# Attention of a hybrid layer: the scores of a head in two 64-row tiles, and the softmax share multiplied in after the values

**Trace summary.** One profiled execution on the slowest core, in us unless ns is written; L12 is line 12 of the kernel. 1 busy time (PEld: TensorE's weight loads), 2 busy tenths in 40 slices (PEclk: granted clock), 3 DMA queues, 4 the chain that ended last, 5 costly groups with the idle time before them and its releaser, 6 DMA issues. The chain is left out here.

```text
span 388.8 us, 6383 instructions; the slowest of 8 cores (383.0 to 388.8 us)
## 1 busy us (share of the span) xinstructions
PE 366.1 (94%) x2586; PEld 315.3 (81%) x2586; DVE 275.3 (71%) x442; ACT 209.7 (54%) x297; POOL 62.8 (16%) x67
## 2 busy tenths in 40 slices
PE   1989999999999999999978999799999999999996
PEld 1778886799899878887875566699999999989995
DVE  1399264659999195499668785507777999998953
ACT  3676124425372572755651654527569888875621
POOL 1000286538500000000103097000000000000000
PEclk9999999999999999999999999959999999999999
DMA  7983014202200510000599913102299999999700
GB/s 179 285 287 88 18 56 116 62 0 82 73 2 0 187 58 0 0 2 1 160 312 335 344 39 137 69 0 74 63 328 328 335 336 326 347 325 337 267 2 30
DMA packets 14207, 58.24 MB, mean 150 GB/s; under 512 B 2617, under 2 KB 4153, under 8 KB 8930
## 3 DMA queue, kind: packets, MB, share of 16 engines
q1 hardware_dynamic: 14178, 57.84, 45.9%
HBM read 56.64 MB, written 1.20 MB: 149 GB/s over the span
## 5 line engine op out<-in xcount | busy, mean ns | idle before, releaser
L1255 DVE TENSOR_TENSOR ff_lo<-ff_raw,ff_hi 128x2048 bf16<-128x2048 f32 x30 | 68.1, 2288 | 5.7 <-ACT ff_hi L798 5.6
L798 ACT CAST ff_hi<-ff_raw 128x2048 fp32r<-128x2048 f32 x30 | 56.8, 1904 | 12.9 <-PE psum L1683 12.0
L1321 PE MATMUL psum<-wa_hi,x_hi 128*128 128x512 f32 x128 | 51.6, 403 | 10.2 <-DVE wa_lo L867 10.2
L1322 PE MATMUL psum<-wa_lo,x_hi 128*128 128x512 f32 x128 | 50.9, 397 | 0.0
L1323 PE MATMUL psum<-wa_hi,x_lo 128*128 128x512 f32 x128 | 50.9, 397 | 0.0
L1680 PE MATMUL psum<-u_s,ff_hi 128*128 128x288 f32 x256 | 49.6, 315 | 0.4 <-DVE ff_lo L1255 0.4
L1680 PE MATMUL psum<-h_s,ff_hi 128*128 128x288 f32 x256 | 42.1, 305 | 0.2 <-DVE h_s L1259 0.2
L1321 PEld LDWEIGHTS psum<-wa_hi,x_hi 128*128 128x128 f32 x128 | 24.5, 191 | 15.8 <-issue 8.5
L1680 PEld LDWEIGHTS psum<-u_s,ff_hi 128*128 128x128 f32 x256 | 36.3, 189 | 0.8 <-DVE ff_lo L1255 0.6
L1680 PEld LDWEIGHTS psum<-h_s,ff_hi 128*128 128x128 f32 x256 | 35.0, 188 | 1.2 <-issue 0.6
L1321 PE MATMUL psum<-x_hi,wb_hi 128*128 128x352 f32 (+1 forms) x96 | 31.6, 329 | 0.0
(11 more groups left out here) (255 smaller groups left out, 729.4 us busy)
## 6 DMA issues: line engine op xcount, KB each, us to landing
ff_raw<-in_wu SPq DMA_DIRECT2D x16, 1024.0 KB, 12.6
ff_raw<-in_wd SPq DMA_DIRECT2D x16, 1024.0 KB, 10.4
wo<-in_wo SPq DMA_DIRECT2D x4, 1024.0 KB, 22.6
x_raw<-in_xt SPq DMA_DIRECT2D x7, 520.0 KB, 11.7
raw<-in_wk SPq DMA_DIRECT2D x8, 256.0 KB, 9.1
raw<-in_wxr SPq DMA_DIRECT2D x8, 256.0 KB, 2.9
raw<-in_wv SPq DMA_DIRECT2D x8, 256.0 KB, 2.6
wq<-in_wq SPq DMA_DIRECT2D x1, 2048.0 KB, 9.3
```

Of the source, the lines that this page charges most:

```text
L798: nc.scalar.copy(ff_hi[i % 4][:], ff_raw[raw_slot(i)][:]).then_inc(ff_rounded, 1)
L1255: nc.vector.tensor_tensor(ff_lo[i % 4][:], ff_raw[raw_slot(i)][:], ff_hi[i % 4][:].bitcast(F32), ALU.subtract).then_inc(ff_split, 1)
L1321: nc.tensor.matmul(out, hi, r_hi, start=first, stop=False)
L1322: nc.tensor.matmul(out, hi, r_lo, start=False, stop=False)
```

**Starting point.**

| what | value |
| --- | --- |
| time, median of 3 runs | 392.26 us (391.23 to 393.01) |
| the profiled execution's own time | 390.57 us |
| its span on the slowest core | 388.8 us |
| TensorE busy, whole span | 366.1 us (94%) |
| TensorE busy, 210 to 245 us (attention) | 33.97 of 35 us, granted clock 1.00 |
| TensorE busy, 245 to 250 us | 3.22 of 5 us, granted clock 1.00 |
| TensorE busy, 255 to 260 us | 5.00 of 5 us, granted clock 0.50 |
| VectorE, ScalarE busy, whole span | 275.3 us, 209.7 us |

**Task.**

```python
# one layer, D_MODEL 1024, 8 heads of 64, SEQ 1024, LRU width 512, D_FF 4096, all float32
h = rms_norm(x, ln1); q, k, v, f, xr, yg = split(h @ w_in)
q, k = rms_norm per head (gains q_gain, k_gain); logf = log_sigmoid(f + b_f); c = cumsum(logf)
s = q . k / 8 + c[t] - c[s], masked where key is later than query
attn = softmax(s) @ v                      # prompt: 1024 keys; stream: 512 past keys + 16
lru_out = gelu(yg) * rg_lru(causal_conv(xr))
x = x + concat(rms_norm(attn) * g_ao, rms_norm(lru_out) * g_lo) @ w_out
y = x + square(relu(rms_norm(x) @ w_up)) @ w_down
```

**Patch.** The keys of positions 512 to 1,023 are stored with the two heads of a pair swapped between the 64-row halves. QZ then holds a head's queries in both halves, with no zeros, and a head's scores are products over 64 rows: one half of TensorE's rows takes keys 0 to 511 and the other half keys 512 to 1,023, in steps of 256, in turn. The probabilities stay unscaled. One over the sum is brought into the layout of the values by a small product with the identity, copied to SBUF by ScalarE, and multiplied onto the pair's values by VectorE. The stream's head keeps its own scaling. The order of ScalarE's and VectorE's work around the heads changes with it: the exponential of head h + 2 follows directly on the copy of head h, for the stream too.

```diff
-def head_queries(first):                       # VectorE
-    for h in range(first, first + H // 2):
-        p, r = h // 2, head_rows(h % 2)
-        scalar_tensor_tensor(QZ[r, h, :], q_n[r, p, 0:P], gqk[r, 0:1], q_rs[r, p, 0:P], mult, mult).then_inc(q_ready, 1)
+def head_queries(half):
+    p = slice(2 * half, 2 * half + 2)
+    for hp in range(2):
+        r = head_rows(hp)
+        for to in (r, head_rows(1 - hp)):
+            last = scalar_tensor_tensor(QZ[to].rearrange(...)[:, p, hp, :], q_n[r, p, 0:P], gqk[r, 0:1], q_rs[r, p, 0:P], mult, mult)
+    last.then_inc(q_ready, 1)

-nc.gpsimd.memset(QZ[:], 0.0)                   # GpSimd
...
-pool.wait_ge(q_ready, H // 2 + 1)
+pool.wait_ge(q_ready, 2)
 (then q_n of the stream is scaled, and QS is filled: qs_ready)

 if h < H:                                      # TensorE, scores(h)
-    for i in range(2):
-        n = slice(i * SPAN, (i + 1) * SPAN)
-        matmul(psum[:, b + i, :], e_row[:, h, :], parts[:, n], start=True, stop=False)
-        if i == 1:
-            matmul(psum[:, b + i, SPAN - P:], ident_b[:], cmask[:], ...)
-        last = matmul(psum[:, b + i, :], QZ[:, h, :], KT[:, h // 2, n], start=False, stop=True)
+    for at in range(0, SPAN, SPAN // 2):
+        for i in range(2):
+            r = head_rows((h + i) % 2)
+            matmul(psum[:, b + i, at:at + SPAN // 2], QZ[r, h, :], KT[r, h // 2, i * SPAN + at:i * SPAN + at + SPAN // 2], ...)
+    matmul(psum[:, b + 1, SPAN - P:], ident_b[:], cmask[:], ...)
+    for i in range(2):
+        last = matmul(psum[:, b + i, :], e_row[:, h, :], parts[:, i * SPAN:(i + 1) * SPAN], start=False, stop=True)

 def turn_probs(h):
-    pe.wait_ge(p_ready, h + 1)
+    pe.wait_ge(*((s_exp, h + 1) if h < H else (p_ready, 1)))

 def pair_values(p):
+    pe.wait_ge(shares_ready, p + 1)
+    for hp in range(2):
+        matmul(psum[head_rows(hp), 6 + p % 2, P:2 * P], rden[:, 2 * p + hp:2 * p + hp + 1].to_broadcast([P, DH]), ident[:], ...)

 # ScalarE
-def pair_out(p):
+def shares_out(p):
     act.wait_ge(pv_done, p + 1)
+    if p >= 2: act.wait_ge(pv_read, p - 1)
-    copy(mix[:, p, 0:P], psum[:, 6 + p % 2, 0:P]).then_inc(pv_read, 1)
+    copy(share_b[:, p % 2, :], psum[:, 6 + p % 2, P:2 * P]).then_inc(shares_copied, 1)
 for h in range(H + 1):
     turned_a(h)
-    if h + 2 < H:
+    if h + 2 <= H:
         softmax_exp(h + 2)
+    if h % 2 == 1:
+        shares_out(h // 2)
     if h == H - 1:
-        softmax_exp(H)
         middle_root(0)
     if h == 1: (gelu)
-    if h % 2 == 1:
-        pair_out(h // 2)
     if h == 6: (square of the recurrent half, mix_squared)

 # VectorE
-def softmax_share(h):  (reciprocal, then probs[:, b, 0:w] * rden -> p_ready)
+def pair_shares(p):    (reciprocal of a pair's two sums -> shares_ready)
+def pair_scaled(p):    (waits for shares_copied; mix[:, p, 0:P] = psum values * share_b -> pv_read)
+def stream_share():    (as softmax_share, for the stream alone)
 for h in range(H + 1):
+    if h % 2 == 1: pair_shares(h // 2)
+    elif h: pair_scaled(h // 2 - 1)
     turned_b(h)
     ...
+    if h + 2 <= H: softmax_top(h + 2)
     if h == H - 1:
-        softmax_top(H)
-    if h + 1 <= H:
-        softmax_share(h + 1)
-    if h == H - 1:
+        stream_share()
         mix_mean(0)
-    if h + 2 < H:
-        softmax_top(h + 2)

 # VectorE, keys of units 4 to 7: two instructions instead of one, the two heads of a pair swapped
```

More of the change, by code:

```diff
@@ L123, in head_rows, with crossed, by_pair @@
     return slice(hp * DH, (hp + 1) * DH)
+def crossed(u):
+    return 4 <= u < PT_N
+def by_pair(x):
+    return x.rearrange("p (a b d) -> p a b d", a=PAIRS, b=2)
 def head_cols(h):
@@ L199, in streaming_step @@
     h_own = sb("h_own", [P, LC, OWN])
-    top, neg_top, den, rden = (sb(n, [P, 2]) for n in ("top", "neg_top", "den", "rden"))
+    top, neg_top = (sb(n, [P, 2]) for n in ("top", "neg_top"))
+    den, rden = (sb(n, [P, H + 1]) for n in ("den", "rden"))
     rs_b = sb("rs_b", [P, TOK])
@@ L298, in streaming_step @@
     u_t = place("u_t", [P, 2, 2, OWN], L + W + 2 * SPLIT_BYTES)
+    share_b = place("share_b", [P, 2, P], L + W + 2 * SPLIT_BYTES)
     assert W + 2 * SPLIT_BYTES + 4 * OWN * 4 <= X - L
@@ L338, in streaming_step @@
     s_done, s_top, s_exp, p_ready = sem("s_done"), sem("s_top"), sem("s_exp"), sem("p_ready")
+    shares_ready, shares_copied = sem("shares_ready"), sem("shares_copied")
     p_turned, pt_a, pt_b, pv_done, pv_read = sem("p_turned"), sem("pt_a"), sem("pt_b"), sem("pv_done"), sem("pv_read")
@@ L529, in _ @@
                 pool.wait_ge(k_ready, u + 1)
-                nc.gpsimd.tensor_tensor(dst[0:r, :].rearrange("p (h d) -> p h d", h=H),
-                                        kn[slot_of_keys(u)][0:r, :].rearrange("p (h d) -> p h d", h=H),
-                                        vecs[0:r, None, V_KROW:V_KROW + DH].to_broadcast([r, H, DH]), ALU.mult).then_inc(k_gained, 1)
+                src = by_pair(kn[slot_of_keys(u)][0:r, :])
+                for hp in range(2):
+                    last = nc.gpsimd.tensor_tensor(by_pair(dst[0:r, :])[:, :, hp, :], src[:, :, 1 - hp if crossed(u) else hp, :],
+                                                   vecs[0:r, None, V_KROW:V_KROW + DH].to_broadcast([r, PAIRS, DH]), ALU.mult)
+                last.then_inc(k_gained, 1)
                 pool.wait_ge(k_gained, u - PT_N + 2)
@@ L773, in softmax_exp @@
                 nc.scalar.activation(probs[:, b, 0:w], psum[:, 2 * b:2 * b + 2, :].rearrange("p a n -> p (a n)")[:, 0:w],
-                                     ACT.Exp, bias=neg_top[:, b:b + 1], accum_out=den[:, b:b + 1]).then_inc(s_exp, 1)
+                                     ACT.Exp, bias=neg_top[:, b:b + 1], accum_out=den[:, h:h + 1]).then_inc(s_exp, 1)
             def turned_a(h):
@@ L784, in turned_a @@
                 nc.scalar.copy(pts[:, 0:4, hp * P:(hp + 1) * P], psum[:, 4, :].rearrange("p (a n) -> p a n", a=4)).then_inc(pt_a, 1)
-            def pair_out(p):
+            def shares_out(p):
                 act.wait_ge(pv_done, p + 1)
-                nc.scalar.copy(mix[:, p, 0:P], psum[:, 6 + p % 2, 0:P]).then_inc(pv_read, 1)
+                if p >= 2:
+                    act.wait_ge(pv_read, p - 1)
+                nc.scalar.copy(share_b[:, p % 2, :], psum[:, 6 + p % 2, P:2 * P]).then_inc(shares_copied, 1)
             def piece_round(i):
@@ L936, in key_norm @@
                     dve.wait_ge(kt_done, u - 5)
-                nc.vector.scalar_tensor_tensor(kn[slot_of_keys(u)][0:r, :].rearrange("p (h d) -> p h d", h=H),
-                                               psum[0:r, key_bank(u), :].rearrange("p (h d) -> p h d", h=H), rs_tok[0:r, u:u + 1],
-                                               rs8[0:r, u % 2, :, None].to_broadcast([r, H, DH]), ALU.mult, ALU.mult).then_inc(k_ready, 1)
+                if not crossed(u):
+                    nc.vector.scalar_tensor_tensor(kn[slot_of_keys(u)][0:r, :].rearrange("p (h d) -> p h d", h=H),
+                                                   psum[0:r, key_bank(u), :].rearrange("p (h d) -> p h d", h=H), rs_tok[0:r, u:u + 1],
+                                                   rs8[0:r, u % 2, :, None].to_broadcast([r, H, DH]), ALU.mult, ALU.mult).then_inc(k_ready, 1)
+                else:
+                    for hp in range(2):
+                        last = nc.vector.scalar_tensor_tensor(by_pair(kn[slot_of_keys(u)][:])[:, :, 1 - hp, :],
+                                                              by_pair(psum[:, key_bank(u), :])[:, :, hp, :], rs_tok[:, u:u + 1],
+                                                              rs8[:, u % 2, hp::2, None].to_broadcast([P, PAIRS, DH]), ALU.mult, ALU.mult)
+                    last.then_inc(k_ready, 1)
             def xr_out(c, g):
@@ L1170, in _ @@
             dve.wait_ge(q_pow, 1)
-            dve.wait_ge(q_zeroed, 1)
-            def head_queries(first):
-                for h in range(first, first + H // 2):
-                    p, r = h // 2, head_rows(h % 2)
-                    nc.vector.scalar_tensor_tensor(QZ[r, h, :], q_n[r, p, 0:P], gqk[r, 0:1], q_rs[r, p, 0:P], ALU.mult,
-                                                   ALU.mult).then_inc(q_ready, 1)
+            def head_queries(half):
+                p = slice(2 * half, 2 * half + 2)
+                for hp in range(2):
+                    r = head_rows(hp)
+                    for to in (r, head_rows(1 - hp)):
+                        last = nc.vector.scalar_tensor_tensor(QZ[to].rearrange("q (a b) n -> q a b n", b=2)[:, p, hp, :],
+                                                              q_n[r, p, 0:P], gqk[r, 0:1], q_rs[r, p, 0:P], ALU.mult, ALU.mult)
+                last.then_inc(q_ready, 1)
             invert_root(q_rs[:, 0:2, :], q_sq[:, 0:2, :], q_t[:, 0:2, :])
@@ L1192, in softmax_top, with pair_shares, pair_scaled, stream_share @@
                 nc.vector.tensor_scalar(neg_top[:, b:b + 1], top[:, b:b + 1], -1.0, None, ALU.mult).then_inc(s_top, 1)
```

(52 more changed lines are left out.)

**Predicted.** TensorE was taken as busy almost without a gap from 210 to 245 us, but the changed pair as paced by the chain through ScalarE. Terms -2 + 2 + 2.5, near +3 us, gave 395.3 us, range 391.0 to 399.5.

**After the run.** Change in run time: +0.81%.

The changed kernel takes 395.88 us (median of 10 runs, 394.12 to 397.24) beside 392.54 us for the kernel before (nine runs): a ratio of 1.0081, 95% interval 1.0059 to 1.0103, so about 3.2 us slower.

The account below looks back on a forecast made before the run.

Parts of the forecast that it names:

- The forecast wait: End of attention: head 7's copy and the root queue later on ScalarE; TensorE's wait for the stream's copy about 2.5 us later.
- This should halve: Score products on TensorE: two 64-row halves working together should halve 2.1 us a head, saving 1.05 us a head.
- The gain in the loop: Pairs of heads: the chain through ScalarE closes at 8.0 us, saving 0.7 us a pair, some 2 us in all.
- TensorE's pace: Pairs of heads: 6.9 us of TensorE work removed a pair; the pair was not expected to run at that pace.
- The loss at the start: Query writes: GpSimd starts about 2.1 us later after VectorE's wider instructions; first values come 1.5 to 2 us later.
- The clock: Longer idle stretches could bring the half clock, seen from 255 to 260 us, earlier; no size given.
- The forecast terms, -2 + 2 + 2.5: Loop saves some 2 us, first values come 1.5 to 2 us later, end wait about 2.5 us later; sum near +3 us.

Follow-up runs that it names:

- all three edits: Changed kernel with ScalarE's end order put back, GpSimd's earlier start, and copies of heads 3 and 5 before the next exponential: 386.22 and 387.96 us.

**Why the prediction was right about the time, and where its steps missed.**

**The main cause.** The kernel became 0.81% slower mainly because ScalarE's instructions at the end of the attention changed their order. The stream's exponential and a square went ahead of the copy of the last head, head 7, and the copy of the last pair's shares, which waits for that pair's values, went ahead of the root of the mean square. From the third pair's values to the stream's values the changed kernel needs 17.4 us, the kernel before 14.8. With this order alone put back the stretch takes 13.8 us and the kernel is 0.68% faster than before the change; with this order alone put into the kernel before, 20.5 us and 1.3% slower (two runs, interval 0.3 to 2.3%). The prediction had about 2.5 us for this; the stretch grew by 2.6. The place and the order were as forecast. The forecast wait was not the whole of it: the prediction had TensorE wait later for the stream's copy, while 1.9 of the 2.6 us lie ahead of the last pair's values, where TensorE now idles 1.47 us for the square itself. The prediction gave no working for its 2.5, so that the size fits is partly luck.

**The products did shorten as forecast.** A head's scores fell from 2.1 to 1.1 us of TensorE. "This should halve" was right.

**The gain in the loop was mis-sized.** The prediction said that TensorE's pace would not be reached, since ScalarE's copy for the odd head stands behind the next exponential: 8.0 us a pair, 0.7 us saved, some 2 us in all. The mechanism was right: with the copies of heads 3 and 5 put ahead of that exponential, the third pair followed the second by 7.3 us instead of 8.1. The pace was near too: the pairs came 8.2 and 8.1 us apart. The term was not. The second gap had been 8.51 us before, not 8.76, so the two gaps gave 0.55 and 0.42 us, 1.0 and not 2. The third gap, from the third to the last pair, belongs to the end and gave nothing: even with the order there put back it took 9.6 us, 9.4 in the kernel before. With whole 128-row products and all else as changed the pairs came 8.7 us apart, and the ratio to the kernel before was 1.0069 beside 1.0081, which the intervals do not separate.

The Trainium skill says the same in general ("TensorEngine Tiling (Array Packing)", section PSUM Bottleneck): "Tiling speeds up TensorE but not PSUM evacuation". The trace agrees: the products halved, and the pair, paced by the exponential and the copies out of PSUM, kept half a microsecond of it.

**The loss at the start was mis-sized the other way.** The prediction had GpSimd start 2.1 us later and the first values come 1.5 to 2 us later. On the profiled cores GpSimd did start 2.1 us later, counted from the first query write (5.3 us after it before, 7.4 now), but its work was 0.5 us shorter, so it finished 1.6 us later (9.5 and 11.1 us), and the first pair's values came 1.0 us later on average. With GpSimd's start moved forward again they came 0.6 us earlier, and the ratio to the kernel before fell from 1.0081 to 1.0057, inside each other's intervals.

**The clock was named but not counted.** The prediction said that longer idle stretches could bring the half clock earlier and gave it no time. From 204 to 212 us, around the wait for the queries, six of eight cores had a granted clock under 1.00, two before. From the first query write to the first values, cores at 1.00 took 14.5 us before, 15.2 in the changed kernel and 14.3 with GpSimd's start moved forward; the other cores took 15.8, 16.1 and 15.6. So at full clock GpSimd's late start is worth the whole loss of 0.8 us, and the greater number of cores at a lower clock adds the rest of the 1.0. The stretch behind the stream's values, part of it at 0.50, took 0.6 us more; with ScalarE's order at the end put back it took 1.4 us less than in the changed kernel. So the wait at the end cost more than its own length.

So the sum came out near. The forecast terms, -2 + 2 + 2.5, add up to 2.5 us where the prediction went on with 3; -1.0 + 1.0 + 2.6, with 0.6 around the low clock and 0.8 in the MLP, is what the two profiles show (4.0 us, where the times give 3.2). That two misses of 1 us cancelled was luck. The 0.8 us in the MLP stays open: the changed kernel's profile alone had a lower granted clock there (0.88 and 0.94 from 268 to 292 us, on all cores), and six kernels of like instructions needed 120.0 to 120.2 us for that part, less than the 120.6 of the kernel before. It is probably not the profile alone: over all ten runs of the changed kernel the mean granted clock is 0.974, and 0.985 or 0.986 over the runs of three kernels with the same order at the end (GpSimd's start moved forward, whole 128-row products, the copies of heads 3 and 5 put ahead). The runs of the kernel before in that series have no clock on record, so how much of the 3.2 us this makes is not shown.

**What to carry to other kernels.**

When an engine stops being the bottleneck, read the order of the engine that takes over: here two copies placed behind an exponential held back 1.1 us of the shorter products, and the order at the end cost 3.6 us in its own stretch. An instruction that waits for late work must not stand ahead of one that does not need it, above all where a stage drains and nothing else can fill TensorE. Test the order on its own before judging the arithmetic: with both orders and GpSimd's start mended, the same change was some 1% faster than the kernel before instead of slower (two runs, 386.2 and 388.0 us beside 389.2 to 392.2).

**What the runs showed of the hardware.**

TensorE's clock fell around short waits. On the profiled core of the kernel before TensorE idled 2.4 us before the stream's values, and the granted clock was 0.89 from 248 to 252 us and 0.50, the level of 1.2 GHz, from 252 to 260. In the five kernels with the wide query writes TensorE waited 1.8 to 3.8 us for the first of them, and on 31 of 40 cores the clock fell to that level between 204 and 212 us (0.50 to 0.56 in some slice of 2 us); in the three with the narrow writes, with waits of up to 3.2 us, on 7 of 24. In the kernel with whole 128-row products the three cores that waited 3.2 us fell there, and the five that waited 1.7 to 1.9 us did not. The wait alone does not decide it: in the kernel with GpSimd's start moved forward one core fell after 2.62 us and another did not after 2.65.

The price can be read behind the stream's values. On the three cores that kept 1.00 from 244 to 268 us (one of the kernel with ScalarE's order at the end put back, two of the one with all three edits) it took 12.7 us from these values to the first sum with the input; on the thirteen other cores of the two kernels 14.4 to 16.0.

There was a third value. Core 2 of the changed kernel, from its table of windows (TensorE, its weight loads, VectorE, ScalarE, GpSimd busy, then the granted clock, DMA share and GB/s):

```profile
268.00:272.00 4.00, 4.00 (x35) 4.00 (x34) 3.41 (x12) 2.51 (x8) 0.00 (x0) 1.00 0.76 246
272.00:276.00 4.00, 4.00 (x28) 3.80 (x26) 3.14 (x12) 2.34 (x8) 0.00 (x0) 0.81 0.06 20
276.00:280.00 4.00, 3.88 (x33) 3.63 (x33) 2.79 (x4) 0.80 (x3) 0.00 (x0) 0.81 0.18 25
280.00:284.00 4.00, 4.00 (x32) 3.93 (x32) 3.01 (x3) 2.24 (x3) 0.00 (x0) 0.81 0.89 358
```

TensorE was busy all that time, so this is not the fall behind a wait. From 268 to 292 us all eight cores of this profile had 0.88 or 0.94, in all seven other profiles 1.00. The same value stood on all eight cores of this profile from about 192 us, to about 196 us on cores 4 to 7 and, with half-clock stretches in between on two of them, to 204 us or later on cores 0 to 3; on core 1, one of the six counted under 1.00 from 204 to 212 us, it was this value and not the half clock. It did not last: from 292 to 330 us core 1 had 1.00 with TensorE busy for all 38 us. The Trainium skill ("TensorE: Matmul & The Clock Gate", section Seeing it yourself) describes a current limit that takes a whole die to 13/16 of the clock; 0.81 agrees with that, and what set it off in this one profile is not shown.
